# Weighted expert rows added into the outputs by indirect DMA, in place of a scratch and a final pass

## The chip, the core and the metric

The kernel runs on one core of a Trainium2 chip. The metric is the device time of one execution in microseconds (us). Three runs of the kernel before gave 1740.18, 1740.21 and 1742.89 us; the median is 1740.21.

## What is computed

One inference step of a decoder layer for 1024 prompt rows and 64 sample rows (1088 tokens of width 1024, float32). Each token is normed and projected, passes a spatial gating branch and a dilated attention branch, and the two are merged: `h = x + m @ w_out`. Then comes the channel mixer, a mixture of experts with which this case is concerned:

```
xn  = rmsnorm(h)
grp = argmax(xn @ w_group_router + b)             # 1 of 4 groups
top_v, top_i = top_k(logits of the 8 experts of grp, 2)
wt  = p_grp * softmax(top_v)                      # two weights a token
y[t] = sum over the token's two experts e: wt * ((silu(xn @ w_gate[e]) * (xn @ w_up[e])) @ w_down[e])
out = h + y
```

There are 32 experts; w_gate and w_up are 1024x512 each and w_down is 512x1024, so each expert has 6 MB of weights. A token has two experts, so an expert has 2176/32 = 68 rows on average, in a block of 128 slots.

## The kernel before, in words

Five engines run their own programs and meet at semaphores: SyncE (SP) issues the loads, TensorE (PE) multiplies, ScalarE (ACT) and VectorE (DVE) copy and split, GpSimd (POOL) issues stores and the indirect DMAs.

**Up to the experts.** Projections, attention and merge come first. In the output projection (nine tiles of tokens in the order `TORD`, the last one the 64 sample rows) VectorE makes `hbuf`, the tile of h (L1961), and the normed rows `x2` (L1968), which POOL stores to `xn_scratch` (L2216). The router's product is L1124. VectorE selects groups and experts (`select`, `one_hot`), and TensorE makes a table with a float32r product (L1147): for each of 32 experts and 128 slots, the number of the row, twice the token plus 0 or 1. VectorE writes it as `tabs` (L1975) and shifted right by one, the token, as `tabt` (L1976). ScalarE takes the exponentials for the weights (L1504, L1506).

**An expert turn.** Expert b's rows are gathered from `xn_scratch` into `xg` by an indirect DMA (slots without a row have an index out of bounds and are skipped). TensorE transposes them (`x_tr`, L1199), ScalarE and VectorE split them into a high and a low float32r part (L1511, L2062). Weights come as six 1 MB chunks of 128x2048 in a ring of six (`eraw`); SP loads one when VectorE has finished with the slot (`load_chunks`, L756). ScalarE rounds each chunk to its high part (`c_hi`, L1497), VectorE subtracts to get the low part (`c_lo`, L2056), into rings of three. Each product is three matmuls (high-high, high-low, low-high): gate and up are L1210 to L1212, down is L1233 to L1235. Between them come Silu (L1515), the product `hidden` (L2066), its transposes (`h_tr`, L1218) and their split (L1519, L2070). The turns overlap: turn b has gate and up of expert b, the transposes of expert b+1's rows, down of expert b-1. ScalarE then copies the products out of PSUM into `yb` (`y_evac`, L1525), after the store of the expert before has landed, and POOL stores `yb` by an indirect DMA to `expert_out_scratch`, row `tabs` (L2239).

The first turns are written out and the later ones are loops: TensorE from turn 13, VectorE from 15, ScalarE and SP from 2, POOL from 3. In a loop an index cannot be taken from a table column directly, so POOL copies the column first (L2228 for a gather, L2236 for a store).

**Beside the turns.** An expert with over 128 rows would need further blocks. `OVER_PE` and `OVER_DVE` prepare those in turns 1 to 14: weights (turn 1), count of rows per expert, block bases, slots, one-hots, the number of overflow blocks (turn 11), a table (L1191, turn 12). With these inputs no overflow block runs.

**The final pass.** After all stores, SP loads the two scratch rows of each token, tile by tile (L784), VectorE computes `h + w0 * y0` (L2121) and `+ w1 * y1` (L2122), and ScalarE's queue stores the tile to the output (L1573).

```
with pool.Fori(3, NE) as b:
    pool.wait_ge(s("xg_tr"), b)
    gather(b, b * 2 - 6)
    store(b - 3, b * 2 - 5)
```

Of the kernel before, what the change touches and what calls it, by code (L numbers as in the profile page):

```python
# [28 lines left out]
P = 128  # L29
# [27 lines left out]
EMPTY = 4096  # L57
# [23 lines left out]
def constants():  # L81
# [24 lines left out]
    for i, t in enumerate(TORD):  # L106
        c[:NSAMP if t == ST else P, CID + 2 * i] = (2 * (col0(t) + p) - EMPTY)[:NSAMP if t == ST else P]
        c[:NSAMP if t == ST else P, CID + 2 * i + 1] = (2 * (col0(t) + p) + 1 - EMPTY)[:NSAMP if t == ST else P]
# [45 lines left out]
def _build(nc, ctx, a, o):  # L154
# [15 lines left out]
    y_d = dram("expert_out_scratch", [2 * T, D])  # L170
# [11 lines left out]
    NA = 50600  # L182
# [126 lines left out]
    tabs = sb("tabs", [P, SLOTB], I32)  # L309
# [3 lines left out]
    idxy = sb("idxy", [P, 1], I32)  # L313
# [36 lines left out]
    eraw = le_.take(NRAW, CW)  # L350
# [11 lines left out]

    YG = ("yg_in0", "yg_in1", "yg_in2", "yg_in3")
    lf = Lay(0)
    yy = [lf.take(2, D) for _ in range(TILES)]
    yo = [y[:, 0, :] for y in yy]
    NYG = 4
# [167 lines left out]
    def chunk_uses(off):  # L535

        return off // NRAW + 1
# [5 lines left out]
    def _(sp):  # L543
# [200 lines left out]
        sp.wait_ge(s("out_mm"), TILES)  # L744

        def load_chunk(kind, j, expert, slot6):

            if kind == "gu":
                w = a["w_gate" if j % 2 == 0 else "w_up"][0, bass.ds(expert, 1), :, :]
                src = w.rearrange("a (p k) f -> p (a k) f", k=KT)[:, 4 * (j // 2):4 * (j // 2) + 4, :]  # L750
                dst = eraw[:, slot6, :].rearrange("p (k f) -> p k f", f=DE)
            else:
                w = a["w_down"][0, bass.ds(expert, 1), :, :]
                src = w.rearrange("a (p k) f -> p (a k) f", k=4)[:, 2 * j:2 * j + 2, :]
                dst = eraw[:, slot6, :].rearrange("p (k f) -> p k f", f=D)
            dma(dst, src).then_inc(s(f"e_in{slot6}"), 16)  # L756

        def load_chunks(plan, b):
            for kind, j, off, expert in plan:
                if not isinstance(b, int) or 6 * b + off >= NRAW:  # L760
                    sp.wait_ge(s("e_split"), b * 6 + (off - NRAW + 1))
                load_chunk(kind, j, expert, off % NRAW)
# [8 lines left out]
        sp.wait_ge(s("table_ready"), 2)  # L771
        nover = sp.value_load(obe[0:1, OVER:OVER + 1], min_val=0, max_val=OVER)
        with sp.If(nover > 0):
            with sp.Fori(0, OVER) as j2:
                with sp.If(j2 < nover):
                    eo = sp.value_load(obe[0:1, bass.ds(j2, 1)], min_val=0, max_val=NE - 1)
                    load_chunks(over_chunks(eo), j2 + NE)
# [13 lines left out]
        for j in range(2):  # L791
            sp.wait_ge(s(f"y_out{j}"), 16 * len(range(j, TILES, 2)))

    @block.tensor
    def _(pe):
# [392 lines left out]
        def over_table():  # L1188
            pe.wait_ge(s("onehot"), 3)
# [4 lines left out]
        OVER_PE = {2: count, 4: block_base, 12: over_table}  # L1194
# [45 lines left out]
        x_tr(1)  # L1240
        h_tr(0)
# [4 lines left out]
        for b in range(2, 13):  # L1246
# [6 lines left out]
        with pe.Fori(13, NE - 1) as b:  # L1253
            gate_up(b, loop_chunks(b), b)
            x_tr(b + 1)
            down(b - 1, loop_chunks(b), b)
            h_tr(b)
# [4 lines left out]
        pe.wait_ge(s("table_ready"), 2)  # L1262
        nover = pe.value_load(obe[0:1, OVER:OVER + 1], min_val=0, max_val=OVER)
        with pe.If(nover > 0):
            with pe.Fori(0, OVER) as j2:
# [9 lines left out]
    def _(act):  # L1275
# [217 lines left out]
        def c_hi(b, off, first=False):  # L1493
            act.wait_ge(s(f"e_in{off % NRAW}"), b * 16 + 16 * chunk_uses(off))
            if not first:
                act.wait_ge(s("e_used"), b * 6 + (off - NSPL + 1))
            act_(ehi[:, off % NSPL, :], eraw[:, off % NRAW, :], ACT.Copy).then_inc(s("e_hi"), 1)  # L1497

        act.wait_ge(s("out_mm"), TILES)
        for off in range(3):  # L1500
            c_hi(0, off, first=True)
# [19 lines left out]
        def y_evac(b, used, first=False):  # L1521
            act.wait_ge(s("e_used"), used)
            if not first:
                act.wait_ge(s("y_st"), b * 16)
            act_(yb, flat(5)[:, 0:D], ACT.Copy).then_inc(s("y_read"), 1)  # L1525
# [23 lines left out]
        turn(1, 1)  # L1549
        with act.Fori(2, NE - 1) as b:  # L1550
            turn(b, None)
        turn(NE - 1, None, last=True)
        y_evac(NE - 1, 6 * NE)
        act.wait_ge(s("table_ready"), 2)
        nover = act.value_load(obe[0:1, OVER:OVER + 1], min_val=0, max_val=OVER)
        with act.If(nover > 0):
            with act.Fori(0, OVER) as j2:
                with act.If(j2 < nover):
                    b = j2 + NE
                    xg_hi(b)  # L1560
                    for off in range(6):
                        c_hi(b, off)
# [3 lines left out]

        for t in range(TILES):
            act.wait_ge(s("yo_ready"), t + 1)
            if t == ST:
                dst, src = o["y_sample"].rearrange("b s d -> (b s) d"), yo[t][0:NSAMP, :]  # L1570
            else:
                dst, src = o["y_prompt"][0, P * t:P * t + P, :], yo[t]
            act.dma_start(dst, src).then_inc(s(f"y_out{t % 2}"), 16)  # L1573
# [3 lines left out]
    def _(dve):  # L1577
# [397 lines left out]
        step(tsc(tabs[:, 0:NE], ps[:, 2, 0:NE], float(EMPTY), None, ALU.add))  # L1975
        tsc(tabt[:, 0:NE], tabs[:, 0:NE], 1, None, ALU.logical_shift_right).then_inc(s("table_ready"), 1)  # L1976
        tt(R["d4"], lgt[:, :, 0:NEG], R["m4"].to_broadcast([P, TILES, NEG]), ALU.subtract).then_inc(s("rt_diff"), 1)
        tt(R["ex"], R["m2"], R["m1"], ALU.subtract).then_inc(s("rt_diff"), 1)

        def weights():  # L1980
# [6 lines left out]
            step(tt(wts[:, :, 1:2], wts[:, :, 0:1], R["ex"], ALU.mult))  # L1987

# [13 lines left out]
        def over_base():  # L2002
            dve.wait_ge(s("count_mm"), 2)
            step(cp(ovl, ps[:, 7, 288:288 + 2 * NE].rearrange("p (a e) -> p a e", e=NE)))
            step(tsc(obase, ovl[:, 0, :], float(P), float((NE - 1) * P), ALU.mult, ALU.add))
# [3 lines left out]
        def over_pos():  # L2009
# [23 lines left out]
        def over_column():  # L2033
            step(tt(in_col, iota(NE, OVER), each(R["blkf"], OVER), ALU.is_equal))
            tt(num_over, in_col, cst[:, CID:CID + 2 * TILES].unsqueeze(2).to_broadcast([P, 2 * TILES, OVER]), ALU.mult)\
                .then_inc(s("onehot"), 1)

        def over_experts():
# [4 lines left out]
            step(cp(obf[:, OVER:OVER + 1], ovl[:, 1, NE - 1:NE]))  # L2043

        def over_tables():
            dve.wait_ge(s("tab_mm"), 2)
            step(tsc(tabs[:, NE:SLOTB], ps[:, 7, 384:384 + OVER], float(EMPTY), None, ALU.add))
            step(tsc(tabt[:, NE:SLOTB], tabs[:, NE:SLOTB], 1, None, ALU.logical_shift_right))
            cp(obe[:, 0:OVER + 1], obf[:, 0:OVER + 1]).then_inc(s("table_ready"), 1)

        OVER_DVE = {1: weights, 3: over_count, 4: over_rank, 5: over_base, 6: over_pos, 7: over_slot, 8: over_where,
                    9: lambda: over_onehot(0), 10: lambda: (over_onehot(1), over_column()), 11: over_experts, 14: over_tables}

        def c_lo(b, off):
            dve.wait_ge(s("e_hi"), b * 6 + (off + 1))
            tt(elo[:, off % NSPL, :], eraw[:, off % NRAW, :], ehi[:, off % NSPL, :].bitcast(F32), ALU.subtract)\  # L2056
                .then_inc(s("e_split"), 1)


# [11 lines left out]

        dve.wait_ge(s("x2_st0"), 16 * 5)
# [12 lines left out]
        hid_lo(0)  # L2085

# [11 lines left out]
        for b in range(1, 15):  # L2098
# [3 lines left out]
        with dve.Fori(15, NE - 1) as b:  # L2102
            turn(b)
# [192 lines left out]
```

## Time and profile before

| | us |
|---|---|
| median of three runs | 1740.21 |
| span of the profiled execution (its own time) | 1741.0 |
| PE busy | 1644.0 (94%) |
| DVE busy | 1022.8 (59%) |
| ACT busy | 775.8 (45%) |
| POOL busy | 310.3 (18%) |

A line of the profile names the engine, the line of the code (L1210) and what is written and read. PE is the matmuls, PEld the weight loads beside them. "Idle before" is the time in which the engine waited, with what released it. The chain of waits is followed back from the last instruction, so it shows what set the end. Times in a timeline or chain are the start from the span's beginning and the length. The granted clock is a share of 2.4 GHz: 1.00 is 2.4, 0.50 is 1.2. Arena tiles are all called `part`.

### The profile page before, as it was taken

The numbers are of one execution on the slowest core, as the hardware profiler recorded it, in microseconds if no ns is written. First come the engines' busy times: TensorE is split into PE (matmuls) and PEld (weight loads), VectorE is DVE, ScalarE is ACT, GpSimd is POOL, SyncE is SP. The second block draws the span as 40 slices with busy tenths as digits, with TensorE's granted clock in tenths as the row PEclk, the third lists the DMA queues.
The fourth block names the chain that finished last, engine by engine and source line by source line (L and its number), as shares of the span: only waits on it lengthen the run. The fifth ranks groups of instructions, "written<-read, shape, count | busy, mean of one in ns | idle before, by whom it ended". The sixth has DMA issues, their size and how long they took to land.

```text
span 1741.0 us, 29580 instructions
## 1 busy us (share of the span) xinstructions
PE 1644.0 (94%) x11760; PEld 1485.5 (85%) x11760; DVE 1022.8 (59%) x1568; ACT 775.8 (45%) x1038; POOL 310.3 (18%) x346
## 2 busy tenths in 40 slices
PE   6999999999989999999999899699999999999990
PEld 5999999999988999989999788578888888888870
DVE  5312412177764443333665333688999899898985
ACT  5222211133324333333312122377777778878760
POOL 0000300100011113111012300022333233333310
PEclk9999999999999999999999999699999999999995
DMA  6312523212233223466733322699999999999967
GB/s 192 115 72 104 177 84 129 92 50 98 72 128 112 97 96 104 147 217 193 277 123 114 102 83 73 252 337 370 383 377 373 370 385 399 388 390 383 389 245 314
DMA packets 124033, 365.79 MB, mean 210 GB/s; under 512 B 20226, under 2 KB 80194, under 8 KB 97715
## 3 DMA queue, kind: packets, MB, share of 16 engines
q1 hardware_dynamic: 103346, 312.77, 49.4%
q0 software_dynamic: 19344, 46.99, 7.3%
q10 hardware_dynamic: 1232, 4.46, 0.7%
q8 instruction: 82, 1.34, 0.3%
q14 instruction: 29, 0.23, 0.0%
HBM read 330.41 MB, written 68.52 MB: 229 GB/s over the span
## 4 chain that ended last, share of the span: by engine, by line
PE 91%; DVE 4%; DMA 3%; ACT 1%; issue 1%; POOL 0%; SPq 0%; DVEq 0%; POOLq 0%; ACTq 0%
PE ps L810 15%; PE ps L812 14%; PE ps L811 14%; PE ps L1210 6%; PE ps L1212 6%; PE ps L1211 6%; PE ps L1233 3%; PE ps L1235 3%; PE ps L1234 3%; PE ps L1130 2%; PE ps L1132 2%; PE ps L1199 2%; PE ps L1131 2%; PE ps L959 2%; DMA part<-expert_out_scratch 1%; PE ps L968 1%
## 5 line engine op out<-in xcount | busy, mean ns | idle before, releaser
L810 PE MATMUL ps<-part,part 128*128 128x256 f32 (+2 forms) x1784 | 557.8, 313 | 10.9 <-DVE part L1849 6.2
L812 PE MATMUL ps<-part,part 128*128 128x256 f32 (+2 forms) x1784 | 543.9, 305 | 0.0
L811 PE MATMUL ps<-part,part 128*128 128x256 f32 (+2 forms) x1784 | 543.8, 305 | 0.0
L2056 DVE TENSOR_TENSOR part<-part,part 128x2048 fp32r<-128x2048 f32 x192 | 438.8, 2292 | 54.9 <-ACT part L1497 49.6
L1497 ACT ACTIVATE part<-part 128x2048 fp32r<-128x2048 f32 x192 | 368.4, 1919 | 124.5 <-PE ps L1212 88.0
L810 PEld LDWEIGHTS ps<-part,part 128*128 128x128 f32 x1784 | 342.5, 192 | 17.0 <-DVE part L1849 7.6
L811 PEld LDWEIGHTS ps<-part,part 128*128 128x128 f32 x1784 | 343.2, 192 | 0.0
L812 PEld LDWEIGHTS ps<-part,part 128*128 128x128 f32 x1784 | 342.3, 192 | 0.0
L1210 PE MATMUL ps<-part,part 128*128 128x512 f32 x512 | 204.4, 399 | 4.5 <-DVE part L2062 3.5
L1212 PE MATMUL ps<-part,part 128*128 128x512 f32 x512 | 200.8, 392 | 0.0
L1211 PE MATMUL ps<-part,part 128*128 128x512 f32 x512 | 200.6, 392 | 0.0
L1585 DVE TENSOR_TENSOR part<-part,part 128x2048 fp32r<-128x2048 f32 x34 | 77.9, 2291 | 120.0 <-ACT part L1296 120.0
L1210 PEld LDWEIGHTS ps<-part,part 128*128 128x128 f32 x512 | 97.2, 190 | 26.2 <-DVE part L2062 4.1
L1212 PEld LDWEIGHTS ps<-part,part 128*128 128x128 f32 x512 | 96.8, 189 | 20.9
L1211 PEld LDWEIGHTS ps<-part,part 128*128 128x128 f32 x512 | 97.0, 189 | 19.1
L1233 PE MATMUL ps<-part,part 128*128 128x512 f32 x256 | 102.5, 400 | 1.9 <-DVE part L2070 1.9
L1235 PE MATMUL ps<-part,part 128*128 128x512 f32 x256 | 100.1, 391 | 0.0
L1234 PE MATMUL ps<-part,part 128*128 128x512 f32 x256 | 99.9, 390 | 0.0
L2231 POOL DMA_INDIRECT part<-xn_scratch,idxc x29 | 79.8, 2751 | 25.2 <-POOL idxc L2228 25.2
L1367 ACT ACTIVATE part<-ps 128x384 f32<-128x384 f32 (+1 forms) x48 | 22.7, 474 | 121.8 <-PE ps L812 121.8
L2168 POOL DMA_DIRECT2D gate_scratch<-part x48 | 26.4, 551 | 268.0 <-ACT part L1367 261.7
L1627 DVE TENSOR_TENSOR part<-ps,part 128x384 f32<-128x384 f32 (+1 forms) x24 | 12.9, 536 | 100.8 <-PE ps L885 76.8
(248 smaller groups left out, 2096.4 us busy)
## 6 DMA issues: line engine op xcount, KB each, us to landing
part<-w_gate SPq DMA_DIRECT2D x64, 1024.0 KB, 8.3
part<-w_up SPq DMA_DIRECT2D x64, 1024.0 KB, 7.4
part<-w_down SPq DMA_DIRECT2D x64, 1024.0 KB, 7.4
part<-w_in SPq DMA_DIRECT2D x25, 1024.0 KB, 5.3
part<-x_prompt SPq DMA_DIRECT2D x16, 512.0 KB, 4.0
part<-expert_out_scratch SPq DMA_DIRECT2D x8, 1024.0 KB, 10.0
gate_scratch<-part POOLq DMA_DIRECT2D x32, 192.0 KB, 2.6
part<-gate_scratch SPq DMA_DIRECT2D x4, 1088.0 KB, 8.2
```

The costliest lines, as they stand in the source:

```text
L810: mm(out, lhs[0](k), rhs[0](k), start=(k == 0), stop=False)
L811: mm(out, lhs[0](k), rhs[1](k), start=False, stop=False)
L812: last = mm(out, lhs[1](k), rhs[0](k), start=False, stop=(k == n - 1))
L1210: mm(bank(2 + j % 2), xgh[:, kk, :], hi[:, k, :], start=(kk == 0), stop=False)
L1211: mm(bank(2 + j % 2), xgh[:, kk, :], lo[:, k, :], start=False, stop=False)
L1212: last = mm(bank(2 + j % 2), xgl[:, kk, :], hi[:, k, :], start=False, stop=(kk == KT - 1))
L1233: mm(bank(5 + half), hTh[:, kk, :], hi[:, k, cols], start=(kk == 0), stop=False)
L1234: mm(bank(5 + half), hTh[:, kk, :], lo[:, k, cols], start=False, stop=False)
L1235: last = mm(bank(5 + half), hTl[:, kk, :], hi[:, k, cols], start=False, stop=(kk == 3))
L1497: act_(ehi[:, off % NSPL, :], eraw[:, off % NRAW, :], ACT.Copy).then_inc(s("e_hi"), 1)
L2056: tt(elo[:, off % NSPL, :], eraw[:, off % NRAW, :], ehi[:, off % NSPL, :].bitcast(F32), ALU.subtract)\
L2231: pool.indirect_dma_start(xg, None, xn_d, bass.IndirectOffsetOnAxis(ap=idxc[:, 0:1], axis=0), bounds_check=T - 1, oob_is_err=False).then_i ...
```

## The change

The weighted rows of each expert are added to the outputs in memory, and the scratch and the final pass are gone.

- SP stores each tile of h to the outputs in the projection loop (`store_h`); the last one, the sample's, goes out after the second weight chunk.
- The table now holds the token only. VectorE writes `tabt` from PSUM in one step and derives `tabp`, the row in the prompt's output: (token - 64) modulo 4096, out of bounds for sample rows. The sample's output takes `tabt` itself, which is out of bounds for prompt rows.
- The weights are computed ahead of the first turn (six steps), multiplied into the one-hot of experts (`prank`), and TensorE makes a table of weights per slot (`weight_table`, 18 float32 products) between expert 1's row transposes and expert 0's hidden transposes; VectorE copies it to `tabw`.
- ScalarE's copy `y_evac` scales each row by its weight. It now waits for both adds of the expert before.
- POOL issues two indirect DMAs per expert with an add: one to the prompt's output, one to the sample's. It waits for the stores of h before the first. Indices come straight from the tables.
- Turns are written out on all engines. The overflow preparation stays in the turns only as far as the number of overflow blocks; the rest runs under `If(nover > 0)` at the end.
- `NRAW` stays 6; `eraw` becomes a list.

```diff
+        def store_h(i):
+            t = TORD[i]
+            sp.wait_ge(s("h_ready"), i + 1)
+            if t == ST:
+                dma(o["y_sample"].rearrange("b s d -> (b s) d"), hbuf[0:NSAMP, t, :]).then_inc(s("h_out1"), 16)
+            else:
+                dma(o["y_prompt"][0, P * t:P * t + P, :], hbuf[:, t, :]).then_inc(s("h_out0"), 16)
+
         for i, t in enumerate(TORD):
             if i >= 2:
-                sp.wait_ge(s("h_ready"), i - 1)
+                store_h(i - 2)
...
+        store_h(TILES - 2)
         sp.wait_ge(s("out_mm"), TILES)
...
+                c = 6 * b + off
+                if c == 2:
+                    store_h(TILES - 1)
...
+                if c >= NRAW:
+                    sp.wait_ge(s("e_split"), c - NRAW + 1)
+                load_chunk(kind, j, expert, c % NRAW)
...
-        with sp.Fori(2, NE) as b:
+        for b in range(2, NE):
             load_chunks(loop_chunks(b), b)
...
         sp.wait_ge(s("all_stored"), 1)
-        for t in range(TILES):
-            w = NSAMP if t == ST else P
-            if t >= NYG:
-                sp.wait_ge(s("yo_ready"), t - NYG + 1)
-            dma(yy[t][0:w, :, :], y_d.rearrange("(t j) d -> t j d", j=2)[col0(t):col0(t) + w]).then_inc(s(YG[t % NYG]), 16)
+        sp.wait_ge(s("h_out0"), 16 * NTILE)
+        sp.wait_ge(s("h_out1"), 16)
...
+        def weight_table():
+            pe.wait_ge(s("onehot"), 3)
+            for n in range(2 * TILES):
+                last = mm(ps[:, 7, 416:416 + NE], in_row[:, n, :].bitcast(F32), prank[:, n, :], start=(n == 0),
+                          stop=(n == 2 * TILES - 1))
+            last.then_inc(s("tab_mm"), 1)
...
-        OVER_PE = {2: count, 4: block_base, 12: over_table}
+        OVER_PE = {2: count, 4: block_base}
...
         x_tr(1)
+        weight_table()
         h_tr(0)
...
-        def y_evac(b, used, first=False):
             act.wait_ge(s("e_used"), used)
-            if not first:
-                act.wait_ge(s("y_st"), b * 16)
-            act_(yb, flat(5)[:, 0:D], ACT.Copy).then_inc(s("y_read"), 1)
+            if first:
+                act.wait_ge(s("table_ready"), 2)
+            else:
+                act.wait_ge(s("y_st"), b * 32)
+            act_(yb, flat(5)[:, 0:D], ACT.Identity, scale=tabw[:, bass.ds(b, 1)]).then_inc(s("y_read"), 1)
...
-        step(tsc(tabs[:, 0:NE], ps[:, 2, 0:NE], float(EMPTY), None, ALU.add))
-        tsc(tabt[:, 0:NE], tabs[:, 0:NE], 1, None, ALU.logical_shift_right).then_inc(s("table_ready"), 1)
+        tsc(tabt[:, 0:NE], ps[:, 2, 0:NE], float(EMPTY), None, ALU.add).then_inc(s("table_ready"), 1)
...
+        def prompt_rows(at, n, have):
+            dve.wait_ge(s("table_ready"), have)
+            step(tsc(tabp[:, at:at + n], tabt[:, at:at + n], float(2 * EMPTY - NSAMP), None, ALU.add))
+            step(tsc(tabp[:, at:at + n], tabp[:, at:at + n], 2 * EMPTY - 1, None, ALU.bitwise_and))
...
             step(tt(wts[:, :, 1:2], wts[:, :, 0:1], R["ex"], ALU.mult))
+            tt(prank, EE, wts.rearrange("p t j -> p (t j)").unsqueeze(2).to_broadcast([P, 2 * TILES, NE]), ALU.mult)\
+                .then_inc(s("onehot"), 1)
+
+        def slot_weights():
+            dve.wait_ge(s("tab_mm"), 2)
+            cp(tabw[:, 0:NE], ps[:, 7, 416:416 + NE]).then_inc(s("table_ready"), 1)
...
-        OVER_DVE = {1: weights, 3: over_count, 4: over_rank, 5: over_base, 6: over_pos, 7: over_slot, 8: over_where,
-                    9: lambda: over_onehot(0), 10: lambda: (over_onehot(1), over_column()), 11: over_experts, 14: over_tables}
+        OVER_DVE = {3: over_count, 5: over_base, 6: over_experts}
...
+        weights()
+        prompt_rows(0, NE, 1)
         dve.wait_ge(s("x2_st0"), 16 * 5)
...
         hid_lo(0)
+        slot_weights()
...
-        for t in range(TILES):
-            dve.wait_ge(s(YG[t % NYG]), 16 * (t // NYG + 1))
-            w = NSAMP if t == ST else P
-            out, (ya, yc) = yo[t][0:w, :], (yy[t][0:w, j, :] for j in range(2))
-            i = TORD.index(t)
-            own.then_wait(stt(out, ya, wts[0:w, i, 0:1], hbuf[0:w, t, :], ALU.mult, ALU.add))
-            stt(out, yc, wts[0:w, i, 1:2], out, ALU.mult, ALU.add).then_inc(s("yo_ready"), 1)
...
+        def add_rows(prompt, sample):
+            pool.indirect_dma_start(y_rows, bass.IndirectOffsetOnAxis(ap=prompt, axis=0), yb, None, bounds_check=NPROMPT - 1,
+                                    oob_is_err=False, compute_op=ALU.add).then_inc(s("y_st"), 16)
+            pool.indirect_dma_start(s_rows, bass.IndirectOffsetOnAxis(ap=sample, axis=0), yb, None, bounds_check=NSAMP - 1,
+                                    oob_is_err=False, compute_op=ALU.add).then_inc(s("y_st"), 16)
+
+        gather(tabt[:, 0:1])
+        pool.sem_inc(s("index_used"), 1)
+        for b in range(1, NE + 3):
+            if b < NE:
                 pool.wait_ge(s("xg_tr"), b)
+                gather(tabt[:, b:b + 1])
+            if b == 3:
+                pool.wait_ge(s("h_out0"), 16 * NTILE)
+                pool.wait_ge(s("h_out1"), 16)
+            if b >= 3:
+                pool.wait_ge(s("y_read"), b - 2)
+                add_rows(tabp[:, b - 3:b - 2], tabt[:, b - 3:b - 2])
...
+        pool.wait_ge(s("y_st"), 32 * NE)
         pool.sem_inc(s("all_stored"), 1)
```

## Rows read from the trace of the kernel before

**Rows 1.** The page: its head, and part 4, the chain by engine

```profile
span 1741.0 us, 29580 instructions
...
PE 91%; DVE 4%; DMA 3%; ACT 1%; issue 1%; POOL 0%; SPq 0%; DVEq 0%; POOLq 0%; ACTq 0%
```

**Rows 2.** Stretches: length, then busy us of PE, PEld, DVE, ACT, POOL; clock, DMA share, GB/s

```profile
1147.21:1383.03 235.82, 234.81 (x1124) 195.69 (x1123) 217.92 (x152) 185.15 (x130) 75.42 (x52) 1.00 0.99 374
1165.13:1219.26 54.13, 54.13 (x266) 45.20 (x265) 48.87 (x34) 42.85 (x30) 16.77 (x12) 1.00 0.99 372
1383.03:1631.58 248.55, 248.55 (x1179) 208.42 (x1178) 224.62 (x130) 199.21 (x140) 78.41 (x56) 1.00 1.00 388
```

**Rows 3.** The chain of waits at the end: start, length, what

```profile
1698.40 1.03 ACT part L1525
...
1700.53 3.21 DMA expert_out_scratch<-part,idxy
```

**Rows 4.** The timeline of the same end

```profile
1700.53 0.97 POOL L2239 DMA_INDIRECT expert_out_scratch<-part,idxy  x1 [0.86 <-POOL idxy L2236]
...
1737.57 0.55 ACTq L1573 DMA_DIRECT2D out_y_sample<-part  x1
```

**Rows 5.** The timeline of the first two experts, waits in brackets

```profile
1117.23 1.23 DVE L2062 TENSOR_TENSOR part<-ps,part 128x1024 fp32r<-128x1024 f32 x1 [2.86 <-ACT part L1511]
...
1134.04 0.75 PE L1218 MATMUL ps<-cst,part 128*128 128x128 f32 x4 [0.53 <-DVE part L2066]
...
1135.88 0.50 PE L1210 MATMUL ps<-part,part 128*128 128x512 f32 x1 [1.09 <-DVE part L2062]
```

**Rows 6.** The timeline of VectorE in turns 1 and 11: first and last overflow step

```profile
1158.43 0.18 DVE L1982 TENSOR_REDUCE part<-part 128x9 f32<-128x36 f32 x1
...
1159.56 0.17 DVE L1987 TENSOR_TENSOR wts<-wts,part 128x9 f32<-128x9 f32 x1
...
1338.31 0.68 DVE L2039 TENSOR_TENSOR part<-part,cst 128x512 f32<-128x512 f32 x1
...
1340.14 6.69 DVE L2056 TENSOR_TENSOR part<-part,part 128x2048 fp32r<-128x2048 f32 x3
```

**Rows 7.** The chain of waits: the router's products and the overflow table's

```profile
1088.80 1.71 PE ps L1124 x16
...
1352.34 1.91 PE ps L1191 x18
```

**Rows 8.** The timeline of one turn in the loops

```profile
1513.23 4.71 DVE L2056 TENSOR_TENSOR part<-part,part 128x2048 fp32r<-128x2048 f32 x2
...
1515.52 1.01 ACT L1525 ACTIVATE part<-ps 128x1024 f32<-128x1024 f32 x1
...
1516.70 1.28 POOL L2236 COPY idxy<-tabs 128x1 int32 x1 [4.21 <-ACT part L1525]
...
1518.88 2.31 DVE L2056 TENSOR_TENSOR part<-part,part 128x2048 fp32r<-128x2048 f32 x1 [0.34 <-ACT part L1497]
...
1527.52 2.73 POOL L2231 DMA_INDIRECT part<-xn_scratch,idxc  x1 [0.86 <-POOL idxc L2228]
...
1533.27 1.01 ACT L1525 ACTIVATE part<-ps 128x1024 f32<-128x1024 f32 x1
```

**Rows 9.** DMA, 1250 to 1655 us: queue's packets, MB, share; issues, us to landing

```profile
q0 software_dynamic: 6480, 13.06, 8.3%
...
expert_out_scratch<-part,idxy POOLq DMA_INDIRECT x22, 8.6
```

**Rows 10.** Stretches, columns as in rows 2

```profile
1104.00:1109.00 5.00, 1.67 (x21) 1.46 (x21) 3.10 (x14) 2.59 (x2) 0.00 (x0) 0.50 1.03 429
1250.00:1655.00 405.00, 403.99 (x1917) 337.98 (x1917) 368.55 (x223) 321.59 (x226) 129.25 (x90) 1.00 1.00 384
```

**Rows 11.** Waits of ScalarE, 1118 to 1698 us: total, times, longest

```profile
ACT part L1497 <- PE ps L1212: 88.0, 99, 6.9
```

**Rows 12.** The timeline of ScalarE before its first Silu

```profile
1129.21 1.28 ACT L1515 ACT_TABLE_LOAD   x1
```

More of the change, by code:

```diff
@@ L56 @@
 SLOTB = NE + OVER
-EMPTY = 4096
+EMPTY = 2048
 EPS = 1e-6
@@ L349, in _build @@
     le_ = Lay(0)
-    eraw = le_.take(NRAW, CW)
+    eraw = [le_.take(CW) for _ in range(6)]
     ehi = le_.take(NSPL, CW, dt=F32R)
@@ L361, in _build @@
     yb = Lay(AFTER_H).take(D)
[L363 to L367, printed above, removed]
+    lr2 = Lay(AFTER_M)
+    eraw += [lr2.take(CW) for _ in range(NRAW - 6)]
+    assert lr2.at <= AFTER_M + NTILE * D
     ps = ctx.enter_context(nc.psum_tensor("ps", [P, 8, 512], F32))
@@ L533, in w_in_count, with raw_uses, over_uses @@
         return 16 * (n + 1)
-    def chunk_uses(off):
-        return off // NRAW + 1
+    NCHUNK = 6 * NE
+    def raw_uses(c):
+        return c // NRAW + 1
+    def over_uses(off):
+        return len(range(off, NCHUNK, NRAW))
     block = ctx.enter_context(nc.Block())
@@ L776, in _ @@
                     eo = sp.value_load(obe[0:1, bass.ds(j2, 1)], min_val=0, max_val=NE - 1)
-                    load_chunks(over_chunks(eo), j2 + NE)
+                    sp.wait_ge(s("e_split"), j2 * 6 + NCHUNK)
+                    for kind, j, off, expert in over_chunks(eo):
+                        load_chunk(kind, j, expert, off)
         sp.wait_ge(s("all_stored"), 1)
-        for t in range(TILES):
-            w = NSAMP if t == ST else P
-            if t >= NYG:
-                sp.wait_ge(s("yo_ready"), t - NYG + 1)
-            dma(yy[t][0:w, :, :], y_d.rearrange("(t j) d -> t j d", j=2)[col0(t):col0(t) + w]).then_inc(s(YG[t % NYG]), 16)
+        sp.wait_ge(s("h_out0"), 16 * NTILE)
+        sp.wait_ge(s("h_out1"), 16)
         sp.wait_ge(s("cache_out"), 16 * len(pieces))
@@ L1192, in over_table, with over_weight_table @@
             last.then_inc(s("tab_mm"), 1)
-        OVER_PE = {2: count, 4: block_base, 12: over_table}
+        def weight_table():
[4 more added lines that the diff above has]
+            last.then_inc(s("tab_mm"), 1)
+        def over_weight_table():
+            for n in range(2 * TILES):
+                last = mm(ps[:, 7, 448:448 + OVER], in_row[:, n, :].bitcast(F32), in_col[:, n, :], start=(n == 0),
+                          stop=(n == 2 * TILES - 1))
+            last.then_inc(s("tab_mm"), 1)
+        OVER_PE = {2: count, 4: block_base}
         def x_tr(b):
@@ L1245, in _ @@
         h_tr(1)
-        for b in range(2, 13):
+        for b in range(2, NE - 1):
             gate_up(b, loop_chunks(b), b)
@@ L1547, in turn @@
             hid_hi(b)
[L1549 to L1552, printed above, removed]
+        for b in range(1, NE - 1):
+            turn(b, b)
+        turn(NE - 1, NE - 1, last=True)
         y_evac(NE - 1, 6 * NE)
-        act.wait_ge(s("table_ready"), 2)
+        act.wait_ge(s("table_ready"), 3)
         nover = act.value_load(obe[0:1, OVER:OVER + 1], min_val=0, max_val=OVER)
         with act.If(nover > 0):
+            act.wait_ge(s("table_ready"), 4)
             with act.Fori(0, OVER) as j2:
@@ L1561, in _ @@
                     for off in range(6):
-                        c_hi(b, off)
+                        over_hi(j2, off)
                     silu(b, b * 6 + 4)
@@ L2096, in turn @@
             hid_lo(b)
-        for b in range(1, 15):
+        for b in range(1, NE - 1):
             turn(b)
@@ L2101, in _ @@
                 OVER_DVE[b]()
-        with dve.Fori(15, NE - 1) as b:
-            turn(b)
         turn(NE - 1, last=True)
@@ L2106, in _ @@
         with dve.If(nover > 0):
+            over_rank()
+            over_pos()
+            over_slot()
+            over_where()
+            over_onehot(0)
+            over_onehot(1)
+            over_column()
+            over_tables()
             with dve.Fori(0, OVER) as j2:
@@ L2111, in _ @@
                     for off in range(6):
[L2112 removed]
+                        over_lo(j2, off)
                     hidden(b)
                     hid_lo(b)
[L2116 to L2122 removed]
     @block.gpsimd
@@ L2242, in _ @@
-        for b in range(3):
-            if b > 0:
-                pool.wait_ge(s("xg_tr"), b)
-            pool.indirect_dma_start(xg, None, xn_d, bass.IndirectOffsetOnAxis(ap=tabt[:, b:b + 1], axis=0),
-                                    bounds_check=T - 1, oob_is_err=False).then_inc(s("xg_in"), 16)
-            if b == 0:
-                pool.sem_inc(s("index_used"), 1)
-        with pool.Fori(3, NE) as b:
-            pool.wait_ge(s("xg_tr"), b)
-            gather(b, b * 2 - 6)
-            store(b - 3, b * 2 - 5)
@@ L2253, in _, with gather @@
-        for i in range(3):
-            store(NE - 3 + i, 2 * NE - 6 + i)
-        pool.wait_ge(s("table_ready"), 2)
+        y_rows, s_rows = o["y_prompt"][0], o["y_sample"].rearrange("b s d -> (b s) d")
+        def gather(index):
+            pool.indirect_dma_start(xg, None, xn_d, bass.IndirectOffsetOnAxis(ap=index, axis=0),
+                                    bounds_check=T - 1, oob_is_err=False).then_inc(s("xg_in"), 16)
+        def add_rows(prompt, sample):
[3 more added lines that the diff above has]
+                                    oob_is_err=False, compute_op=ALU.add).then_inc(s("y_st"), 16)
```

112 lines of the change are left out of this document (52 added, 60 removed).

## The prediction

> **What bounds the kernel now.** I read the page first: its chain of work that ended last is 91% TensorE [rows 1], so what counts is TensorE's queue and whatever stands behind it. Then I read the stretches between transposes of gathered rows, one expert turn apart. From the 14th turn on TensorE is busy in every microsecond, at a granted clock of 1.00 (2.4 GHz): 14 turns take 248.55 us, 17.75 each [rows 2]. The 13 turns before them take 235.82, which is 5.02 more than 13 x 17.75; three of those, with the count and the block bases, hold 0.87 of it (54.13 - 53.26). So an expert turn is as long as its matrix work. The DMA engines are at a share of 1.00 there as well, which must be kept in mind.
>
> The chain at the end shows the other part [rows 3]: TensorE's last product is copied at 1698.40 to 1699.43, the last expert rows land in the scratch at 1703.74 (1700.53 + 3.21), and then the final pass reads the scratch back, adds, and stores. Its last store is issued at 1737.57 [rows 4] and the span ends at 1741.0. After 1703.74 there are 37.3 us in which no matrix work runs.
>
> The sum below is made against the span of this profiled execution, 1741.0 us (the page gives no other time for it). The median of the runs is 1740.21, 0.8 less, and I take that off at the end. A measurement of this kernel can tell about 0.2%, 3.5 us, from no change.
>
> **The final pass goes.** In its place, the last two adds must land. After the copy at 1699.43, POOL needs 0.86 us between the ready index and its indirect DMA, and 0.97 for the DMA instruction [rows 4]. The index copy itself is gone. The first add begins at 1700.3. The second begins at 1701.3 if its preparation runs beside the first, at 1702.1 if not; I take the middle, 1701.7. A store of one expert's rows landed 3.21 us after it began [rows 3]; an add also reads its destination, which no row shows. Between 3.21 (the read is hidden) and 6.42 (it is a second passage as long), I take 3.21, because the second add has few rows that are not skipped and the first has a head start of 1.4 us. The last add lands at 1704.9: **-36.1** (ends: 1704.5 and 1708.5, -36.5 and -32.5).
>
> **The overflow preparation goes from the turns.** Only the count, the block bases and the number of overflow blocks stay ahead of the end. Of the 5.02 us, 0.87 stay, so **-4.15**. The last of these parts moves from turn 11 to turn 6: its steps hold the vector engine from 1338.31 to 1340.14, 1.83 us, and an integer copy like the steps of [rows 6], 0.2, joins them. In plain turns that engine is busy 224.62 of 248.55 us [rows 2], so 1.7 us of a turn are free; 2.03 - 1.7 gives **+0.3** (ends 0 and 2.0). The small copy that fetches the weight table after expert 0 is 0.2 us of the same spare time.
>
> **The weights move ahead of the first turn.** On the vector engine that is 1.30 us, plus one product over 576 columns (0.8, scaled from two 2048-column passes in 4.71 us [rows 8], rounded up), plus two steps like the six (0.45): 2.55 us. They are hidden, because the engine waited 2.86 us before it split the first gathered rows [rows 5]. If that cover were gone, all 2.55 would be on the path, as TensorE waits for that split. One table step fewer in front of the first gather is worth **-0.2**, the pitch of those steps.
>
> **The weight table on TensorE** is 18 products in full float32 between the transposes of expert 1's rows and those of expert 0's hidden values. The router's 8 such products took 1.71 us in 16 records [rows 7]: 0.214 each, 3.85 for 18. The float32r table of the same count took 1.91. The nearest row is the router's, the same type and nearly the same width. TensorE stands idle for 0.53 + 1.09 us just there [rows 5], so **+2.2**; as the split weights behind it will be ready sooner, I take **+2.0** (ends 0.3, from the float32r row, and 3.85, nothing hidden).
>
> **The early stores of h.** SyncE stores eight tiles during the output projection, each behind a wait that the next load had anyway, so that load goes out one issue later and has two tiles' time to land; POOL's wait for them before the first add comes two turns after the last is issued, so it is free. The ninth, 256 KB, goes out ahead of the third weight chunk, which now also waits for that tile. By the rate of the burst of chunks, 429 GB/s [rows 10], it costs 0.6 us on the way to the first gather: **+0.4** (ends 0 and 0.6).
>
> **Each turn** has two adds for one store, and two index copies fewer on POOL. First, when they land. The copy of the products ends at 1516.53. POOL's index copy beside a split pass of the vector engine (1513.23 to 1517.94) does not end before that pass, and a gather takes 2.73 us where the one in the tail took 0.97 [rows 4, 8]. So the first add is issued by 1518.9; the second falls into the next pass (1518.88 to 1521.19) and begins at about 1521.2. A store lands 8.6 us after it begins [rows 9]: 1529.8. The next copy, which now waits for both adds, is due at 1533.27 [rows 8]. That leaves 3.5 us for reading the destination, so **0**. Behind that copy stand the hidden values and all later splits of ScalarE.
>
> Second, DMA time. In 405 us the software queue moved 13.06 MB for 8.3% of sixteen engines, 2.57 us per MB [rows 9]. Half of that is stores: 0.286 MB a turn. If the destination is read at the price of a gathered row, 0.74 us a turn is added. The stream moved 384 GB/s there, the burst 429 [rows 9, 10], so a turn of 6.8 MB has 1.9 us to spare, and ScalarE's splits wait for TensorE, not for weights [rows 11]: **0**. The Trainium skill speaks against this (DMA: Bandwidth & Descriptors, Specifications): it puts a core's share of HBM at about 358 GB/s, by which a turn had no room at all and the adds would cost what the second case below gives; the 384 and 429 here are above that figure, so I hold to the trace.
>
> Unrolling: turns written out and turns in a loop both come to 17.75 where nothing is added, so 0. The copy that now scales by a weight stays 1.0 us [rows 8], unless it needs another function table (last case).
>
> **Sum:** 1741.0 - 36.1 - 4.15 + 0.3 - 0.2 + 2.0 + 0.4 = 1703.25; less 0.8, **1702.5** rounded. Its own ends give 1699.5 to 1710.
>
> **Rivals.** *The DMA engines are full.* For it: a share of 1.00 through the whole stage. Against it: the burst. Then 0.74 us a turn over 30 turns adds 22 us: 1724.5, still faster. The Trainium skill (Collectives: The Full Stack, The bandwidth ceiling) holds that an add in the DMA path costs a second read, not arithmetic, about half the rate; by that this case is no worse than its 22 us.
>
> *The adds land late*, the case on the other side. The copy of a turn, the two adds and the next copy form a ring: 1.0 for the copy, 4.7 until the second add begins, then its landing. With a landing of 12.0 us the ring equals 17.75; at 13.3 it costs 1.27 us a turn, 38 us in 30 turns, and eats the whole gain. With both adds at twice a store's 8.6, the ring is 22.9: 5.1 a turn, 153 us in 30 turns, about 1855. For it: queues are full and each add reads before it writes. Against it: most rows of the second add are skipped, and few bytes remain.
>
> *The scaling copy needs another table than Silu.* Two loads a turn would fall on ScalarE, which is busy 199.21 of 248.55 us [rows 2]; that is some spare time, but the splits run just ahead of TensorE. From nothing to 2.6 us a turn (two loads of 1.28 us [rows 12]): 1702.5 to 1780. Plain copies share Silu's table here, so it is unlikely.
>
> **Chances.** Forecast 0.74, full DMA engines 0.14, late adds 0.09, tables 0.03 (a third of it slower, two thirds about the same). Faster: 0.74 + 0.14 = 0.88; the same 0.02; slower 0.10. The range runs from the forecast's lower end to just above the second case, 1699 to 1726; late adds, tables and the forecast's tails stay out, about 0.17.
>
> **What would show it.** Right: turns of 17.75 us between the transposes in both halves; a gap of some 6.5 us between TensorE's end and the span's end; adds that land within 12 us; one product group of 3.8 us before turn 1. Wrong: the scaling copy waiting for an add; ScalarE's splits waiting for weight chunks; table loads inside the turns; the first gather's split late on the vector engine.

## The result and the profile after

The kernel after takes 1744.86 us (median of 11 runs, 1742.25 to 1748.15), the kernel before 1741.77 beside it: ratio 1.0019, 95% interval 1.0010 to 1.0028. Forecast were 1702.5 us and a range to 1726. The profiled execution of the kernel after has a span of 1743.0 us, 2.0 more than the one before.

The page's head and the chain by engine, as in [rows 1]:

```profile
span 1743.0 us, 28255 instructions
...
PE 67%; DMA 21%; DVE 6%; ACT 4%; issue 1%; POOL 0%; SPq 0%; POOLq 0%; DVEq 0%; ACTq 0%
```

TensorE holds 67% of the chain instead of 91%, and DMA has 21% instead of 3%. So something is waiting for transfers that did not wait before. Two stretches, cut at the starts of the transposes of gathered rows (line 1228), say where; the third belongs to the weight table and is used further down. Columns as in [rows 2]:

```profile
1150.66:1294.30 143.64, 143.19 (x684) 119.50 (x683) 130.25 (x84) 114.65 (x80) 49.95 (x24) 1.00 1.01 369
1294.30:1694.52 400.22, 387.07 (x1765) 311.28 (x1764) 335.44 (x190) 300.14 (x210) 126.76 (x63) 1.00 1.00 362
1130.00:1140.00 10.00, 10.00 (x65) 9.30 (x64) 7.04 (x5) 6.67 (x6) 0.99 (x1) 0.86 0.67 230
```

The first stretch has 8 turns of 17.96 us on average, with TensorE busy all the time but 0.45 us. The second has 21 turns of 19.06 (400.22 / 21); TensorE is idle for 13 us in it (the ends of products are modelled, so that understates the 27 us by which 21 turns exceed 21 x 17.75). The break is sharp: the turns on either side of 1294.30 take 17.76 and 19.28. What ScalarE waits for from 1250 to 1655 us (total, times, longest) answers to [rows 11]:

```profile
ACT part L1525 <- DMA part<-w_gate: 67.4, 40, 3.2
ACT part L1525 <- DMA part<-w_down: 17.4, 38, 0.6
ACT part L1525 <- DMA part<-w_up: 6.2, 14, 0.6
ACT part L1525 <- PE ps L1241: 5.8, 7, 1.5
```

Before, the splits waited for TensorE alone; now they wait for weight chunks, 91 us in 405. The view of the DMA in the same stretch, as in [rows 9]:

```profile
DMA packets 27694, 147.46 MB, mean 364 GB/s; under 512 B 8221, under 2 KB 8221, under 8 KB 11209
...
q1 hardware_dynamic: 18528, 134.89, 87.6%
q0 software_dynamic: 9146, 12.28, 12.0%
...
part<-w_gate SPq DMA_DIRECT2D x43, 1024.0 KB, 14.6
...
out_y_prompt<-part,tabp POOLq DMA_INDIRECT x22, 9.8
out_y_sample<-part,tabt POOLq DMA_INDIRECT x22, 11.5
```

A weight chunk lands 14.6 us after its issue, where it took 8.3 in the kernel before. That delay built up step by step in the turns that still looked healthy. The same row of the kernel after, from 1150 to 1170 us and from 1290 to 1310 us:

```profile
part<-w_gate SPq DMA_DIRECT2D x2, 1024.0 KB, 7.2
```

```profile
part<-w_gate SPq DMA_DIRECT2D x2, 1024.0 KB, 14.4
```

In eight turns a chunk became 7.2 us later, 0.9 a turn. The six raw chunks held that much in reserve; when it was used up, every further turn was late by its own shortfall.

At the end, the timeline and then the rows of the block's end (line 150: duration in ns as least/median/most, start):

```profile
1728.46 1.11 ACT L1560 ACTIVATE part<-ps,tabw 128x1024 f32<-128x1024 f32 x1 [8.69 <-PE ps L1264]
1730.35 1.55 POOL L2276 DMA_INDIRECT out_y_prompt<-part,tabp  x1 [6.46 <-ACT part L1560]
1732.21 1.55 POOL L2278 DMA_INDIRECT out_y_sample<-part,tabt  x1 [0.30 <-issue]
```

```profile
L150 SPq COMPARE_BRANCH  x1: 38/38/38, 1737.0 to 1737.0; - x1
L150 POOLq DRAIN  x1: 5667/5667/5667, 1737.1 to 1737.1; - x1
L150 SPq DRAIN  x1: 7/7/7, 1737.2 to 1737.2; - x1
```

The last add has landed at about 1737.0, which releases POOL and, through it, SP; then POOL drains its queue for 5.67 us, and only then does the program end. In the kernel before the same drain took 9.55 us, but from 1703.8, under the final pass. So 14.5 us lie behind the start of the last copy at 1728.46, where 42.6 lay behind 1698.40: 28.1 saved there, and 30.1 lost ahead of it.

### The profile page after: what moved, and what is told of

Its sections match the earlier page's. It is cut to its first block, busy times and chain, and to the rows that moved or that the text cites. A ratio compares the mean times of both kernels' runs of the same rounds, so it can differ in the third digit from the quotient of the medians.

```text
span 1743.0 us, 28255 instructions
## 1 busy us (share of the span) xinstructions
PE 1659.3 (95%) x11778; PEld 1486.3 (85%) x11778; DVE 993.7 (57%) x1533; ACT 778.0 (45%) x1038; POOL 329.1 (19%) x317
## 3 DMA queue, kind: packets, MB, share of 16 engines
q8 instruction: 94, 1.54, 0.4%
## 4 chain that ended last, share of the span: by engine, by line
PE 67%; DMA 21%; DVE 6%; ACT 4%; issue 1%; POOL 0%; SPq 0%; POOLq 0%; DVEq 0%; ACTq 0%
DMA part<-w_gate 19%; PE ps L826 15%; PE ps L828 14%; PE ps L827 14%; DVE part L2094 4%; ACT part L1525 3%; PE ps L1146 2%; PE ps L1148 2%; PE ps L1147 2%; PE ps L1239 2%; PE ps L975 2%; PE ps L1241 2%; PE ps L1240 2%; PE ps L984 1%; PE ps L901 1%; PE ps L1001 1%
## 5 line engine op out<-in xcount | busy, mean ns | idle before, releaser
L2276 POOL DMA_INDIRECT out_y_prompt<-part,tabp x32 | 61.8, 1931 | 283.4 <-ACT part L1560 257.2
L2278 POOL DMA_INDIRECT out_y_sample<-part,tabt x32 | 95.5, 2984 | 9.8 <-issue 9.8
L2210 POOL DMA_DIRECT2D gate_scratch<-part x48 | 26.5, 553 | 268.1 <-ACT part L1394 261.9
## 6 DMA issues: line engine op xcount, KB each, us to landing
part<-w_gate SPq DMA_DIRECT2D x64, 1024.0 KB, 14.5
part<-w_down SPq DMA_DIRECT2D x64, 1024.0 KB, 14.5
```

Source lines behind the costliest of these rows:

```text
L2278: pool.indirect_dma_start(s_rows, bass.IndirectOffsetOnAxis(ap=sample, axis=0), yb, None, bounds_check=NSAMP - 1, oob_is_err=False, comput ...
```

## The experiments

The theory: **in the turns the DMA engines had nothing to spare before the change, and the adds' reads of their destination come on top.** The rivals: the add itself is dear (a read and a write that depend on each other), or the second DMA with its skipped rows is. Runs of one kernel stand beside runs of the kernel before on the same chip. e1 to e4, e7, e9, e11, e13 and e14 ran once each, and repeated runs of one kernel lie up to 10 us apart (e10: 1723.95 to 1733.73), so for these the turns and landings of the trace carry the argument, not the last microseconds of the time.

**Plain stores (e1).** Both DMAs write without adding.

```diff
-  oob_is_err=False, compute_op=ALU.add).then_inc(s("y_st"), 16)
+  oob_is_err=False).then_inc(s("y_st"), 16)
```

> Both indirect stores stay, with every packet, but write plainly: the rows of the second expert replace those of the first, so the destination is not read. The changed kernel's late turns (between transposes of gathered rows, from 1332 us on) take 19.06 us, 1.31 over TensorE's 17.75. If that is the price of reading the destination: turns of 17.75 to 17.9 and a span near 1717. If it is the price of the second DMA and its skipped rows: turns of 19.0 and a span near 1741. If the copy waits for the stores to land: no wait of that kind shows in the changed kernel, so nothing more is expected from this side.

Measured: 1717.88 us (before 1740.80). Turns are 17.75 us to the end, and the DMA from 1250 to 1655 us looks as it did before:

```profile
q0 software_dynamic: 9795, 13.07, 8.7%
...
part<-w_gate SPq DMA_DIRECT2D x46, 1024.0 KB, 8.4
```

Against its runs of before, e1 gains 22.9 us and the kernel after loses 3.1: 26 us hang on the add. What of it is the reading of the destination, e7 tells. The two index tables, the unrolled turns and the second DMA as a plain store cost nothing in the turns.

**One add without the sample add (e2), and one plain store (e3).** The second DMA is left out in both.

```diff
-  pool.indirect_dma_start(s_rows, ... sample ..., compute_op=ALU.add)
```

> The adds to the sample's output are left out (its experts' part is missing); the adds to the prompt's output stay. If the price is the reading of the destination: some 64 of 68 rows are still read, so turns of 18.9 to 19.0 and a span near 1738. If it is the second DMA with its 128 mostly skipped rows: turns of 17.75 to 17.9 and a span near 1715.

> One plain store per expert to the prompt's output, none to the sample's: the DMA traffic of a turn is that of the kernel before. Both theories of the price: turns of 17.75, chunks landing within 9 us, TensorE's end near 1700 and a span near 1713, of which 13 us lie behind TensorE's end. If turns stay over 18.5, the price is none of the adds' (the written-out turns, the order on POOL), and both theories fall.

Measured: 1747.50 and 1712.69 us; the span of the first is 1745.6, 8 us more than was expected if the reading is the price. With the add, 21 late turns of 19.12 us and chunks that land after 14.8; without it, turns of 17.75 and 8.4. The late stretch of e2:

```profile
1292.68:1694.14 401.46, 387.18 (x1766) 311.21 (x1764) 335.28 (x190) 299.73 (x210) 62.50 (x42) 1.00 1.00 360
```

The second DMA is not the price.

**A third add whose rows are all skipped (e4).**

```diff
+  pool.indirect_dma_start(s_rows, ... nowhere ..., compute_op=ALU.add)
```

> A third indirect add per expert whose 128 rows are all skipped. If skipped rows cost nothing (the price is the reading): turns of 19.0 to 19.2 and a span under 1748. If the second DMA and its skipped rows were the 1.31 us, about the same comes on top: turns of 20.2 to 20.4, over the 19 late turns and those made late by it 25 to 35 us, a span of 1768 or more.

Measured: 1738.79 us, turns of 19.02. Skipped rows cost the turns nothing. Its profiled execution ended 6.0 us sooner than that of the kernel after: TensorE ended 4.4 us earlier (its first turn began 3.6 us earlier, at 1112.33), and the part behind that was 1.6 shorter, with a drain of 3.18 us (more of that below).

**Plain gathers in place of the add (e7, e9).** From e3, one or two more gathers of the expert's own rows into spare tiles.

```diff
   gather(tabt[:, b:b + 1])
+  pool.indirect_dma_start(spare[0], None, xn_d, ... tabt[:, b:b + 1] ...)
```

> The kernel with one plain store per expert (turns of 17.75 us, span 1710.9), with one more gather of the same 68 rows per turn into a buffer that nothing reads: as many bytes read as the adds read from their destination, but as a plain copy. If the DMA engines are simply full, so that any byte costs its time: 0.7 us a turn once the ring's lead is eaten, late turns of 18.4 to 18.5 and a span near 1725. If a plain stream has room and the add alone holds the engines longer than its bytes: turns of 17.75 and a span of 1711.

> The same with two more gathers per turn, twice the bytes of the adds' reading. Engines simply full: turns of 19.1 to 19.2, a span near 1740. Room for plain copies: late turns under 18.4, a span under 1724, and the add's price (1.31 us a turn) is then at least twice that of its bytes.

Measured: 1741.12 and 1767.40 us (before 1742.63). Each held against its own run of before, that is 27 us for the first gather and 26 for the second, where the add costs 26 (the kernel after against e1) and 35 (e2 against e3). The late stretches, columns as above, of e7 (21 turns of 18.84) and of e9 (23 turns of 20.01):

```profile
1294.41:1690.13 395.72, 383.89 (x1765) 312.57 (x1764) 333.50 (x189) 298.33 (x210) 104.36 (x63) 1.00 1.00 381
```

```profile
1263.28:1723.56 460.28, 428.30 (x1933) 344.81 (x1932) 365.95 (x207) 325.52 (x230) 178.47 (x92) 0.99 0.99 372
```

A plain read of the same rows does most of the same harm, from the same turn on (e7 breaks at 1294.41): a late turn is 1.09 us over 17.75, where the add makes it 1.31 (after) and 1.37 (e2). So some four fifths of the price is that of a turn's further bytes, and 0.2 to 0.3 us a turn at most are left for what is particular to the add, such as its arithmetic or its order of read and write; no run takes that part by itself. Nor does a run tell whether it is the engines that are full or the memory that they read. (In the GB/s of the kernels with adds the destination's reads are not counted: a turn of the kernel after moves 6.91 MB by the trace, and so does one of e1.) Both forecasts of these runs were too low, since they still priced a gather by its share alone.

**The kernel before, with one more gather per turn (e11).** POOL's loop is written out for it.

```diff
   gather(b, b * 2 - 6)
+  pool.indirect_dma_start(spare, None, xn_d, ... tabt[:, b:b + 1] ...)
```

> The kernel before, with one more plain gather of the expert's 0.28 MB of rows into a spare tile in each turn from 2 on, used by nobody; the final pass and the plain stores stay. Theory A, that the 16 DMA engines had nothing to spare in the turns of the kernel before (its 384 GB/s are what they sustain): the later turns go from 17.75 to some 18.8 us, the landing of a weight chunk from some 8 to some 14 us, and the time rises by 20 to 28 us, to 1762 to 1770. Theory B, that a turn of 17.75 us had room for 0.74 us of packets and only the add is dear: turns stay at 17.75 us and the time within 3 us of 1742.6.

Measured: 1757.79 us (before 1741.29), 16.5 more, less than theory A's 20 to 28 and far more than theory B's 3. The last 13 turns take 18.76 us, and a chunk lands 13.4 us after its issue:

```profile
1435.64:1679.56 243.92, 236.51 (x1094) 193.43 (x1092) 207.04 (x118) 184.26 (x131) 92.63 (x65) 1.00 1.00 384
```

The kernel before stood at the edge. Fewer turns were late; three of the turns with overflow preparation, 19.47, 18.36 and 19.77 us here, took 18.65, 18.35 and 19.77 without the gather, so the DMA engines had more time in them. That this is the whole reason is argued, not shown.

**A ring of ten raw chunks (e5).**

```diff
-    NRAW, NSPL = 6, 3
+    NRAW, NSPL = 10, 3
```

> The changed kernel with a ring of ten raw chunks in place of six (the four new slots lie where h was, free once its stores have landed). If chunks arrive too slowly from turn 10 on and a chunk's lead over its use is what the early turns eat, four chunks more are four times some 3 us of lead: the slow turns begin some 9 turns later, the span falls by 10 to 12 us to about 1732. If the late turns are long for another reason (the copy's wait, POOL, ScalarE), the time stays at 1743.

Measured: 1730.73 us, ratio 0.9932 (0.9911 to 0.9953). Turns stay at 17.75 until 1452.61, nine turns longer, and then become 18.99; a chunk lands 26.5 us after its issue. The shortfall per turn remains, and the four chunks, 4/6 of a turn or 11.8 us, are most of the 14 us gained on the kernel after: a larger reserve, not a higher rate.

**SP waits for the last adds, POOL does not (e6).**

```diff
-        sp.wait_ge(s("all_stored"), 1)
+        sp.wait_ge(s("y_st"), 32 * NE)
...
-        pool.wait_ge(s("y_st"), 32 * NE)
-        pool.sem_inc(s("all_stored"), 1)
```

> The changed kernel, but SyncE waits for the last adds, and POOL, which issued them, goes to its end at once. In the changed kernel POOL's drain begins at 1737.1, after the adds have landed, and takes 5.67 us with nothing else running. If the drain's length is fixed, it now begins at about 1733.8 and the span is 3 us shorter. If it waits for something that follows the DMAs themselves (it ended 9 to 12 us after the last issue in both kernels), the span stays within 1 us.

Measured: 1743.02 us, ratio 1.0001 (0.9989 to 1.0012).

```profile
L150 POOLq DRAIN  x1: 9469/9469/9469, 1729.3 to 1729.3; - x1
L150 SPq COMPARE_BRANCH  x1: 38/38/38, 1734.2 to 1734.2; - x1
```

Counted from the start of the last copy, the drain begins 5.1 us earlier (3.5 instead of 8.6) but is 3.8 longer. It outlasts the adds by 4.6 us instead of 5.8, and the part behind that copy's start falls from 14.5 to 13.2. Most of it is not hidden by starting it earlier.

**Skipped gathers (e13, e14).** The kernel after, with one or two more gathers per turn that move no row.

> The changed kernel with one more gather in each turn from 3 on whose indices are all out of bounds, so that it moves no row; everything else as it was. POOL's drain at the end took 5.67 us in the changed kernel, in the kernel with the ring of ten and in the one with the float32r table alike, 3.18 with a third skipped add per turn, and 9.1 to 9.5 with plain stores, always after all transfers had landed. Theory A, that its length goes by what POOL's DMAs were (how many descriptors they had) and not by what is under way at the end: it changes, to some 3 us or to another value between 1 and 9.5, and the end moves by that. Theory B, that it goes by the last DMAs alone: 5.67 again. Turns stay at 19.0 to 19.1 us by both.

> Two such gathers in each turn. Theory A: the drain changes again, by about as much as from none to one if it goes by the number of descriptors; Theory B: 5.67 us. Turns stay at 19.0 to 19.1 us by both.

Measured: 1739.31 and 1746.64 us (before 1740.03), late turns of 19.00 and 19.12, so skipped gathers cost the turns as little as skipped adds. The drains of e13 and of e14:

```profile
L150 POOLq DRAIN  x1: 2645/2645/2645, 1734.6 to 1734.6; - x1
```

```profile
L150 POOLq DRAIN  x1: 4891/4891/4891, 1739.7 to 1739.7; - x1
```

From 5.67 to 2.65 and back to 4.89: what POOL issued over the whole kernel seems to count, as the last two adds were the same. It isn't a simple count of DMAs, as one more and two more move it in different directions. What rule it follows stays open.

**The weight table as float32r (e8).** The weights are rounded for it.

```diff
-  last = mm(ps[:, 7, 416:416 + NE], in_row[:, n, :].bitcast(F32), prank[:, n, :], ...
+  last = mm(ps[:, 7, 416:416 + NE], in_row[:, n, :], num_col[:, n, :], ...
```

> The weight table's products read the one-hot rows and the weighted columns as float32r, in place of float32; the routing weights are rounded to float32r by that. Theory A, that the two passes of a float32 product and the clock that fell behind them make the first turn late: the 36 passes of 4.34 us become 18 of some 1.9 us, the step from the second to the third gathered transpose goes from 17.84 to some 15 to 16 us, and the time falls by about 2 us to 1743. Theory B, that the time there is a wait for the weights of the router and not the products: the step stays at 17.8 us and the time within 1 us of 1744.9.

Measured: 1741.48 us, ratio 0.9998 (0.9989 to 1.0007). Timelines of TensorE there, the kernel after first, then e8:

```profile
1132.82 1.04 PE L1228 MATMUL ps<-cst,part 128*128 128x128 f32 x8
1133.70 4.51 PE L1213 MATMUL ps<-part,part 128*128 128x32 f32 x36
1138.02 1.09 PE L1247 MATMUL ps<-cst,part 128*128 128x128 f32 x4
1138.76 0.78 PE L1239 MATMUL ps<-part,part 128*128 128x512 f32 x1
```

```profile
1130.17 1.04 PE L1228 MATMUL ps<-cst,part 128*128 128x128 f32 x8
1130.97 2.16 PE L1213 MATMUL ps<-part,part 128*128 128x32 f32 x18
1132.98 0.75 PE L1247 MATMUL ps<-cst,part 128*128 128x128 f32 x4
```

The 36 products are gone for 18 of half the time, and from this transpose to the next one it is 14.58 us instead of 17.84 (before: 14.59). Theory A holds. With the float32 table the granted clock was 0.86 on average from 1130 to 1140 us (the third stretch above), so a part of them ran at the lower of the two levels, 1.2 instead of 2.4 GHz; TensorE had gone through the 36 narrow products. The products behind it took up to 0.78 us where they take 0.39 elsewhere.

The clock didn't fall there every time. e4, e6 and e13 have the same 36 products, but this step takes 16.30 us in all three, and the granted clock stayed at 1.00; e6, columns as above:

```profile
1127.00:1137.00 10.00, 10.00 (x70) 9.19 (x69) 6.69 (x5) 7.31 (x7) 0.99 (x1) 1.00 0.70 230
```

So of the 3.25 us over the 14.59 of before, 1.71 are the products and 1.54 the lower clock.

**Together (e10: ring and SP's wait; e12: with the table too).**

> Ring of ten raw chunks and SP's wait for the last adds in place of POOL's, together. Theory A, that the two are independent (the ring delays the turns in which the DMA engines are full, POOL's drain at the end overlaps the last adds): 1730.7 less 1 to 1.9, so 1729 to 1730. Theory B, that the drain at the end takes as long whenever it starts: 1730.7 as with the ring alone.

> The ring of ten, SP's wait for the last adds, and the weight table as float32r products (routing weights rounded to float32r) together. Theory A, that the engines are short by about the same time in each turn and a deeper ring and an earlier start only move the turn from which TensorE waits: the start that is 3.3 us earlier counts in full, so 1728.3 - 3.3 = 1725. Theory B, that once the DMA engines are full their stream alone sets the end, and TensorE's start no more: 1728, as without the table.

Measured: 1728.26 us, ratio 0.9919 (0.9901 to 0.9936), and 1726.19 us, ratio 0.9902 (0.9885 to 0.9918). Both beat the kernels before and after, by about 1%. Of e10 against the ring alone, and of e12 against e10, the intervals overlap, so the theories named there are not told apart.

## Why the prediction was wrong

**The step that failed: "a turn of 6.8 MB has 1.9 us to spare".** There was next to nothing to spare. The 429 GB/s came from 5 us of almost nothing but weight chunks (1.97 of 2.15 MB); over the turns no run here averaged more than 391 in 250 us. The kernel before showed this in the row beside the one I quoted, from 1250 to 1655 us:

```profile
q1 hardware_dynamic: 19543, 142.30, 91.3%
```

91.3% and the 8.3% of [rows 9] are the whole of the engines' time: 16.2 + 1.5 us in a turn of 17.75. That alone doesn't prove a limit, since the same weights' packets took 16.7 us in the late turns; e7 and e11 do, where one more gather made turns of 18.8.

**The size of the rival.** "The DMA engines are full" was right in kind. Its 0.74 us for the read was nearly right: software packets rose from 1.47 to 2.29 us per turn (8.3% of 17.75, 12.0% of 19.06), by 0.82. But the weights' packets became slower as well, from 16.21 to 16.70, so a turn grew by 1.31. The first turns were paid from the ring's reserve; 21 turns by 1.31 and 2.5 us in the last one make 30, against the rival's 22. Some 1.6 of those 2.5 are the clock: TensorE had waited 2.8 us for VectorE, and then the granted clock was 0.50.

```profile
1721.00:1724.30 3.30, 3.04 (x7) 2.46 (x8) 0.21 (x1) 0.00 (x0) 2.59 (x2) 0.50 0.35 41
```

e1, with turns of 17.75, has the same at its end (0.50 from 1693.7 to 1697.0, behind a wait of 1.9 us), so this part doesn't hang on the adds.

The Trainium skill's figure of about 358 GB/s for a core (DMA: Bandwidth & Descriptors, Specifications) is below the rates of the turns in all runs here, 360 to 391 GB/s, so it was not their limit; but that a turn had no room, e7 and e11 confirm. The Trainium skill's statement that a collective's add costs a second read and not arithmetic (Collectives: The Full Stack, The bandwidth ceiling) agrees with e7 in the main: a plain read of the rows costs 1.09 us in a late turn, the add 1.31.

**The final pass:** -36.1 forecast, -28.1 measured. This step failed too, by a term that the sum did not have. The copy and the first add began as said, 1.9 us behind TensorE's end. The second add began 0.5 later, because an add holds POOL for 1.55 us where a store held it for 0.97, and landed after 4.7 us, within my ends of 3.21 and 6.42. The rest, 6.0, is POOL's drain and the block's end, which I had not priced, though the drain stood in the trace of before, hidden by the final pass.

**The overflow preparation:** it left the turns, but the 3.85 us net are not seen in the time. The eight turns before 1294.30 take 143.64 us, in the kernel before 143.50; behind it the DMA sets their length. Where the DMA doesn't, most of the term is there: the 29 turns from the third transpose to the last take 516.75 us in e1 and 516.50 in e3 against 519.87 before, 3.1 and 3.4 less.

**The weight table:** forecast +2.0, measured +3.25 (17.84 against 14.59). The price and the hiding were about right: with the clock at 1.00 (e6) the products took 4.10 us, 0.25 over the forecast's 3.85, and added 1.71. The other 1.54 is the lower clock, which my sum did not have.

**What was right:** the weights on VectorE were hidden (it still waited 1.72 us before it split the first gathered rows), the adds landed in time (the second 11.5 us after its start in the median, 13.0 at most, and every next copy began at least 0.6 us later, so the slower rival did not happen), no table load came into the turns (the scaling copy takes 1.1 us), and unrolling cost nothing (e1). The first gather's transpose began at 1115.92, 1.75 us later than before, against +0.2; but it lies between 1111.95 and 1115.98 in these runs, whatever the kernel, so that difference says nothing, and the early stores' +0.4 can't be told from it.

The terms close on the profiled span: -28.1 at the end, +26.5 in the turns (30 from the DMA and the clock, less the 3.6 of overflow preparation that went), +3.6 ahead of them (1.75 for the first gather and 3.25 for the table, less a first turn 1.4 shorter), +2.0 together; forecast were -36.1, -3.85 and +2.2.

## What to carry to other kernels

Before a transfer is added to a stage, add up the shares of all queues in it, the large ones too, and take the rate of that stage, not of a burst. Landing times that grow from turn to turn while the turns stay level show a reserve that is being used up: a deeper ring then buys one fixed amount. And an operation that goes from the end uncovers what it hid; read what else runs beneath it, down to the queue's drain.

## What was not expected of the hardware

POOL's drain at the block's end took from 1.05 us (e9) to 9.55 us (before), always ended past the last landing, and took exactly 5667 ns in three kernels with the same DMAs (after, e5, e8). In e9 it left 6.5 us behind the start of the last copy, in the kernel after 14.5.

All kernels here show a DMA share of 0.99 to 1.01 in the turns, those with turns of 17.75 and those with 20.01 us. The share does not tell a stage that is nearly late from one that is; the landing time does.
